# Two transformer blocks on one core: gates of the first expert layer written in bursts of four indirect transfers

**Profile.** The page is one execution under the profiler, slowest core; times in us unless marked ns, Lnnn a source line. Parts: engine busy times, 40 slices in busy tenths (PEclk is TensorE's granted clock), DMA queues, the critical chain, the costliest instruction groups (busy, mean ns, idle before and its releaser), DMA issues.

```text
span 2796.0 us, 38726 instructions
## 1 busy us (share of the span) xinstructions
PE 2549.8 (91%) x12676; PEld 1989.4 (71%) x12676; DVE 2036.1 (73%) x4029; ACT 1273.7 (46%) x2139; POOL 1140.9 (41%) x1481
## 2 busy tenths in 40 slices
PE   8999899999989988899999999999987878887776
PEld 7887688878878876799999888887775333333322
DVE  7785577787767864699999567676776776677665
ACT  5554555555545554455555455545442222222221
POOL 4434045244324401178787633331103444444442
PEclk9999999999999997999999999999998999999999
DMA  9986799789869965455555799997838999999996
GB/s 364 371 313 224 284 364 372 269 331 371 312 252 373 367 216 188 136 168 185 182 181 183 250 389 391 394 390 279 306 114 342 421 421 414 413 418 418 415 419 291
DMA packets 217528, 873.30 MB, mean 312 GB/s; under 512 B 38272, under 2 KB 38400, under 8 KB 183744
## 3 DMA queue, kind: packets, MB, share of 16 engines
q0 software_dynamic: 118496, 511.47, 47.0%
q1 hardware_dynamic: 98768, 359.38, 35.4%
q10 hardware_dynamic: 144, 1.05, 0.1%
HBM read 786.70 MB, written 152.17 MB: 336 GB/s over the span
## 4 chain that ended last, share of the span: by engine, by line
PE 60%; DMA 13%; POOL 12%; DVE 9%; issue 4%; ACT 3%; POOLq 0%; ACTq 0%; DVEq 0%; SPq 0%
PE ps L1759 12%; DMA arena<-both_rows,arena 12%; POOL gate_cells L530 11%; PE ps L1687 10%; PE ps L1688 10%; PE ps L1689 10%; PE ps L2089 7%; PE ps L1761 6%; DVE arena L1599 2%; PE ps L2055 1%; DVE w_lo L1036 1%; PE ps L1854 1%; PE ps L1731 1%; ACT w_hi L632 0%; ACT arena L827 0%
## 5 line engine op out<-in xcount | busy, mean ns | idle before, releaser
L1036 DVE TENSOR_TENSOR w_lo<-raw,w_hi 128x1024 fp32r<-128x1024 f32 x665 | 811.5, 1224 | 312.8 <-ACT w_hi L632 305.2
L632 ACT ACTIVATE w_hi<-raw 128x1024 fp32r<-128x1024 f32 x665 | 702.3, 1058 | 500.2 <-DMA raw<-in_stream 342.9
L2089 PE MATMUL ps<-arena 128*128 128x512 f32 x1024 | 477.9, 614 | 136.7 <-ACT arena L827 136.5
L1759 PE MATMUL ps<-act_both,w_hi 128*128 128x512 f32 x1408 | 503.0, 400 | 3.3 <-DVE act_both L1064 3.1
L2089 PEld LDWEIGHTS ps<-arena 128*128 128x128 f32 x1024 | 190.4, 193 | 413.5 <-ACT arena L827 215.8
L1599 DVE SCALAR_TENSOR_TENSOR arena<-arena 128x1024 f32<-128x1024 f32 x256 | 313.6, 1225 | 194.3 <-DMA arena<-both_rows,arena 193.2
L563 POOL DMA_INDIRECT arena<-both_rows,arena x256 | 289.2, 1130 | 373.9 <-PE ps L2089 341.8
L502 POOL DMA_DIRECT2D both_rows<-arena x512 | 279.2, 552 | 389.7 <-DVE arena L1119 380.0
L1687 PE MATMUL ps<-w_hi,act_both 128*128 128x512 f32 (+1 forms) x990 | 386.6, 390 | 23.3 <-DVE act_both L1656 5.9
L1761 PE MATMUL ps<-act_both,w_lo 128*128 128x256 f32 x1408 | 396.1, 281 | 0.0
L1688 PE MATMUL ps<-w_lo,act_both 128*128 128x512 f32 (+1 forms) x990 | 384.2, 388 | 0.0
(11 more groups left out here) (254 smaller groups left out, 3625.9 us busy)
## 6 DMA issues: line engine op xcount, KB each, us to landing
raw<-in_stream SPq DMA_DIRECT2D x675, 512.0 KB, 3.2
arena<-in_stream POOLq DMA_DIRECT2D x128, 512.0 KB, 9.2
both_rows<-arena POOLq DMA_DIRECT2D x512, 128.0 KB, 5.9
both_rows<-in_stream POOLq DMA_DIRECT2D x128, 512.0 KB, 6.7
gate_cells<-hot POOLq DMA_DIRECT2D x32, 512.0 KB, 21.3
hot<-gate_cells POOLq DMA_DIRECT2D x128, 128.0 KB, 6.8
gate_cells<-hot POOLq DMA_INDIRECT x256
arena<-both_rows,arena POOLq DMA_INDIRECT x256, 10.8
```

The source lines that it names most:

```text
L632: act.activation(w_hi[:, u % SPLIT, :], raw[:, u % RAW, :], ACT.Copy).then_inc(hi_done, 1)
L1036: dve.tensor_tensor(w_lo[:, u % RAW, :], raw[:, u % RAW, :], w_hi[:, u % SPLIT, :].bitcast(F32), ALU.subtract).then_inc(lo_done, 1)
L1759: pe.matmul(ps[:, bank, :], high, act_both[:, :, k, :], start=k == 0, stop=k == KD - 1, skip_group_check=True)
L2089: ins = pe.matmul(ps[:, 2 * (n % 2) + half, :], diags[:, p % DIAG_RING, :], row[:, p % ROW_RING, D + 512 * half:D + 512 * half + 512], sta ...
```

**Timings so far.**

| | before |
|---|---|
| measured time, median of 3 (lowest to highest) | 2803.98 us (2802.84 to 2811.54) |
| profiled execution, its time and its span | 2797.84 us, 2796.0 us |
| TensorE busy, share of the span | 2549.8 us, 91% |
| GpSimd busy, share of the span | 1140.9 us, 41% |
| mean granted TensorE clock | 0.977 |
| the scatter of the gates (line 530) in the chain that ended last | 11% of the span |

**Task.**

```python
def _peer(x, w_q, sub_keys, w_down, w_up):
    ...
    best, pos = lax.top_k(cand, PEER_TOPK)
    expert = jnp.take_along_axis(cand_idx, pos, axis=-1)
    gate = jax.nn.softmax(best, axis=-1)
    ...
    def per_block(args):
        x_blk, e_blk, g_blk = args
        u = w_down[e_blk]
        a = jnp.einsum('td,ted->te', x_blk, u).astype(jnp.float32)
        hg = (jax.nn.gelu(a, approximate=False) * g_blk).astype(w_up.dtype)
        return jnp.einsum('te,ted->td', hg, w_up[e_blk]).astype(x_blk.dtype)
```

**Modification.** The transfers are counted through all items and put on four semaphores in turn instead of two. The wait for the item two before is gone. Before every fourth transfer but the first, GpSimd waits until the first three transfers of the burst before have landed; the fourth may still be under way. The wait before `load_gates` covers all four semaphores.

```diff
+BURST = 4
...
-        scattered = [sem(f"scattered{b}") for b in range(TB)]
+        scattered = [sem(f"scattered{a}") for a in range(BURST)]
...
                 for n in range(ITEMS):
                     pool.wait_ge(value_ready, n + 1)
-                    if n >= TB:
-                        pool.wait_ge(scattered[n % TB], 16 * K16 * (n // TB))
                     for k in range(K16):
-                        q = column(n) + k
+                        at, q = K16 * n + k, column(n) + k
+                        if at and k % BURST == 0:
+                            for a in range(max(0, at - BURST), at - 1):
+                                pool.wait_ge(scattered[a % BURST], 16 * (a // BURST + 1))
                         pool.indirect_dma_start(gate_cells[:, :], bass.IndirectOffsetOnAxis(ap=cell[:, q:q + 1], axis=0),
-                                                weights[:, q:q + 1], None).then_inc(scattered[n % TB], 16)
+                                                weights[:, q:q + 1], None).then_inc(scattered[at % BURST], 16)
...
-                for b in range(TB):
-                    pool.wait_ge(scattered[b], 16 * PICKS // TB)
+                for a in range(BURST):
+                    pool.wait_ge(scattered[a], 16 * PICKS // BURST)
```

**Effect.** Slower: a run takes 1.8% more time than it did.

The change made the kernel slower: 2849.36 us (median of 9 runs, 2842.46 to 2880.7) against 2803.81 us for the kernel before (median of 10), a ratio of 1.018 with a 95% interval of 1.0144 to 1.0215. So the slowdown is clear of noise, but it is not settled whether it reaches 2%. The medians stand 45.5 us apart, a ratio of 1.016; the ratio of 1.018 also has in it two of the nine runs that took 2876 and 2881 us, for which nothing on record gives a reason. The forecast was 2835 us.

A forecast was written before the change was run, and what follows sets the result against it. It took GpSimd's 256 transfers in the first expert layer as the bound: 63 added landing waits at 0.5 us make 32 us, nothing given back, on about 2803 us. Forecast 2835 us, range 2808 to 2892.

The forecast's parts named there:

- The end of the scatter sets the end of the layer: First expert layer: gate writing and TensorE's features end within 2 us, so a later writing end passes on nearly in full.
- The landing of the third transfer is not covered: At each burst's head: 2.37 us landing against 1.57 us covered, about 0.8 us open; 0.5 us average taken, 63 x 0.5 = 32 us.
- Issues that become shorter: Waits replace 1.3 to 2.0 us issues held up by VectorE with 0.97 us ones; burst keeps 6.25 us, time about 2803 us.
- Mid-stage landings slower than the last one: In mid-stage of the first expert layer's scatter: slower landings would reach some 1.5 us per burst, +95 us.

**Why the direction held and the size fell short.**

The forecast was 2835 us, 31 us more than before; measured were 2849.36 us, 45.5 us more. The main cause: before each burst of four, GpSimd waits for the landing of the third transfer of the burst before, and that landing comes too late to be covered by the one issue behind it. Idle time between the 256 transfers rose from 82.4 to 142.6 us, the issues became 13.5 us shorter in total, and the whole scatter, the writing of the gates, took 46.7 us longer (445.0 us against 398.3). With as many waits kept, but each for a landing one burst older, the writing took 395.4 us and the kernel 2800.2 us against 2805.1 us before (ratio 0.9985, interval 0.9972 to 0.9998): the cost lies in the exposed landing, not in the wait instructions.

- **The end of the scatter sets the end of the layer: right.** The forecast said that scatter and TensorE's features end within 2 us of each other, so that a longer scatter passes to the end nearly in full. TensorE stood still for 50.4 us between its features and the next stage, where it had waited 5.95 us before. From the scatter's last start to the next layer's first gather it took 544.0 us before and 544.7 us after, so nothing was given back later, as the forecast had it.
- **The landing of the third transfer is not covered: right, but mis-sized.** The forecast counted 2.37 us from the end of an issue to the moment when GpSimd goes on, from the one last transfer of the scatter, and set against it the 1.57 us that the fourth transfer covers, and took 0.5 us per burst on average, 63 x 0.5 = 32 us in all. Measured was 46.7/63 = 0.74 us per burst, which is in the main the sum of two terms: more idle time at the head of a burst, less what the issues became shorter (next point). A single landing was a poor sample: in mid-stage the marks lie 2.02 us after the issue on average, and the next burst started 2.80 us after the third's issue had ended. The idle time at the head of a burst rose from 0.30 to 1.31 us on average, about 1 us instead of the 0.5 us taken, so this term was too small by half.
- **Issues that become shorter: left out of the sum, and they happened in part.** The forecast named this as the strongest way to no slowdown: the waits fall into stretches in which VectorE holds up the issue, so that short issues take the place of long ones. Issues were 13.5 us shorter in total, 0.21 us per burst, against the 1 us of idle time. The two errors, idle time too small and no shorter issues, point in opposite directions, so part of what brought the 32 us near the 46.7 us is luck. With VectorE's split of the weights into a high and a low part cut to 8 of 1024 columns for 112 of 128 units, the mean issue fell from 1.19 to 1.02 us (one run), which shows that the split is what lengthens them. The Trainium skill, GPSIMD Engine Reference, section 1 (Specifications), says that GpSimd's SBUF interface is shared with VectorE and contended by VectorE operations with two SBUF inputs, as the split is. The trace agrees: 49 of 256 issues took 1.5 us or more in the changed kernel, and 8 with the split cut.
- **Mid-stage landings slower than the last one, named as the way to +95 us: partly so.** They are slower because of the weight stream. With the stream cut to 8 of 1024 columns for 112 of 128 units, landings came 1.25 us after the issue instead of 2.02, and the scatter took 417.9 us (one run): of the 46.7 us, 27.1 went, and 417.9 - 398.3 = 19.6 stayed. Most of the rest belongs to the stream too: of the idle time that this run still adds at the heads of bursts, 16.8 of 24.5 us stand at the 15 bursts in the stretches at both ends, where most of the units left whole are loaded, and the 48 bursts between add 0.16 us each. With VectorE's split cut instead, landings stayed at 2.15 us. The 1.5 us per burst behind the +95 us were not reached: idle time rose by 1.0 us per burst. In the last bursts of the changed kernel, with stream and split both at rest, a landing took 1.17 us, and GpSimd went on 0.77 us after it; that sum of 1.94 us is still more than the 0.30 + 0.97 + 0.30 = 1.57 us of the fourth transfer, so the wait costs 0.37 us per burst even with both at rest.

The Trainium skill, DMA: Bandwidth & Descriptors, section "Anatomy of one DMA — SWDGE (gpsimd) path", gives a fixed cost of about 2.0 us for a transfer that GpSimd issues. The trace agrees when all else rests: 0.97 + 1.17 = 2.14 us from the issue's start to the landing. Beside the weight stream it is 1.19 + 2.02 = 3.2 us, so the figure is not constant here. By the packet records of the trace, the last of a transfer's 16 packets starts 1.41 us after the issue's end beside the stream and 0.75 us at rest, and its landing mark follows 0.61 and 0.42 us later: most of the delay passes before the packets start. What holds them back there, packets of the stream ahead of them or something else, was not tried.

**What to carry to other kernels.**

A wait for the landing of a transfer costs what the issues behind it do not cover, and it is paid at every turn: one issue with its gaps, 1.57 us, did not cover a landing and restart of 1.94 us at rest and 2.8 us beside a stream. Where such transfers are throttled, try a wait for one that lies a whole burst further back; in this kernel the same number of waits was then free. Read the landing under the load of the stage itself, over many transfers, not from the last one.

**What the runs showed of the hardware that was not expected.**

- The landing of a scatter of 128 values of 4 bytes depends on what else the DMA engines carry: 1.17 us after the issue at rest, 1.25 us with the stream cut, 2.0 to 2.2 us beside 512 KB every 2.88 us. Most of the difference passes before the transfer's packets start.
- A wait that is already met costs nothing that can be seen: the gap was 0.30 us with three waits in it and without. Where a wait was met late, the next issue began 0.77 us after the landing mark.
- TensorE's granted clock fell to the lower of its levels, 1.2 GHz, after it stood idle, and was back soon after it began again. In the windows view of the kernel after (time, then busy time and count of PE, PEld, DVE, ACT and POOL, granted clock, DMA share, GB/s) it is 0.50 in the idle stretch and 0.97 from 1640 to 1660 us, with 87 matmuls where the kernel before, at 1.00 (last line), gave 90 in 20 us. The kernel before has such a dip too, of 6.8 us beside its 5.95 us of idle time, so the clock added next to nothing:

```profile
1590.00:1620.00 30.00, 0.00 (x0) 0.00 (x0) 0.00 (x0) 0.00 (x0) 21.25 (x22) 0.50 0.02 1
...
1640.00:1660.00 20.00, 20.00 (x87) 16.50 (x86) 11.90 (x22) 9.97 (x16) 7.92 (x15) 0.97 0.97 355
```

```profile
1620.00:1640.00 20.00, 20.00 (x90) 16.58 (x89) 14.26 (x24) 9.75 (x15) 7.46 (x14) 1.00 1.02 396
```
